# One convolution block computed inside the kv projection, and the follow-up steps moved by a block

### Which function is being tuned?

```python
h = RMSNorm_pre(x) * (1 + scale1) + shift1            # x: 512 tokens x 1024, float32
q_lat, kv_lat, k_rope, z, xBC, dt, gate_a, gate_b = split(h @ w_in)
xs, B, C = split(silu(causal_conv4(xBC)))             # 2048 | 1024 | 1024 channels
A  = MLA(q_lat, kv_lat, k_rope) @ w_o_attn            # latent attention, causal
Bo = SSD(z, xs, B, C, dt) @ w_o_ssm                   # 8 groups, chunked scan
x  = x + gate1 * RMSNorm_post((sigmoid(gate_a) * A + sigmoid(gate_b) * Bo) @ w_out)
x  = x + gate2 * RMSNorm_post2(relu(h2 @ w1)**2 @ w2) # h2: normed, modulated x
```

### What was edited?

Block B0's weight tile is fetched ahead of the modulation tiles and split with kv's. Its product is summed beside kv, chunk by chunk, in a bank of its own (`M2`); the other blocks keep the two banks in turn. To make room, kv's four tiles lie packed in the first three places of the ring. B0's convolution and silu stand ahead of kv's follow-up (`kd`), ScalarE empties kv's banks in the order 2, 3, 0, 1, the pieces of C begin a block later, and the links stand a block later, but for the two of the decays (`dt_own`, `dt_sum`), which stay.

```diff
-    order += [("mm", "ql", 0, 0, 2), ("ev", "ql", 0), ("kd",)]
+    order += [("mm", "ql", 0, 0, 2), ("ev", "ql", 0)]
-    links = [[("fold", "ql", 0)], [("qrms",)], [("qrep",), ("lat_t",)], [("uq",), ("dt_own",)],
-             [("qn_t",), ("dt_sum",), ("qr_t",)], [("uk",), ("kr_t",), ("seg",)]]
+    links = [[], [("fold", "ql", 0)], [("qrms",), ("dt_own",)], [("qrep",), ("lat_t",)], [("uq",), ("dt_sum",)],
+             [("qn_t",), ("qr_t",)], [("uk",), ("kr_t",), ("seg",)]]
...
-                later[1].append(("ct",))
+                later[1].insert(0, ("ct",))
...
-        if fill and filled * Y_FILL < (at + 1) * pieces_in:
+        if at and fill and filled * Y_FILL < (at + 1) * pieces_in:
             filled += 1
             fill_in()
         order.append(("silu", kind, f))
+        if at == 0:
+            order.append(("kd",))
...
-        _units = [("kv", 0, _h, False) for _h in range(KV_UNITS)]
+        _units = [("kv", 0, _h, False) for _h in range(KV_UNITS)] + [("B", 0, 0, False)]
...
-    _to = min(_last + RING - (KV_UNITS - 1 if _s[0] == "kv" else 1), len(SPLITS) - 1)
+    _to = min(_last + RING - (2 if _s[0] == "kv" else 1), len(SPLITS) - 1)
...
+    def pre_bank(n):
+
+        return (W[(n - 1) % 2], w_free[(n - 1) % 2], (n - 1) // 2 + 2) if n else (M2, S["b0_free"], 1)
...
+                    b0 = SPLIT_AT["B", 0, 0]
+                    if k == 0:
+                        lo_ready(pe, b0)
...
+                    for m, (wx, hx) in enumerate(((whi, hhi), (whi, hlo), (wlo, hhi))):
+                        ins = pe.matmul(M2[:, :], half_of(wx, b0, k * P, P), hx[:, k, :], start=k == 0 and m == 0,
+                                        stop=k == KC - 1 and m == 2)
+                    if k == KC - 1:
+                        ins.then_inc(S["w_done"], 1)
...
+                if name == "cw" and u0 == 0:
+                    pe.wait_ge(S["b0_free"], 1)
...
-                for tb in range(TB):
+                for tb in (2, 3, 0, 1):
...
-                for s in range(KV_UNITS):
+                for s in range(EARLY_SPLITS):
                     lo_of(dve, s, S["w_lo"])
```

More of the change, by code:

```diff
@@ L121 @@
 KV_UNITS = KC // KV_ROWS
+KV_LEN = KV_ROWS * KVD
+EARLY_SPLITS = KV_UNITS + 1
 FIRST_ADA = 2 * KC
@@ L228 @@
         _units = [(_s[0], 0, _h, True) for _h in range(2)]
-    elif _s[0] == "pre":
+    elif _s[0] == "pre" and _s != ("pre", "B", 0):
         _units = [(_s[1], _s[2], 0, False)]
@@ L243, in split_of, with split_before, split_at @@
     if step[0] == "kv":
-        return SPLIT_AT["kv", 0, KV_UNITS - 1]
-    if step[0] == "pre":
+        return EARLY_SPLITS - 1
+    if step[0] == "pre" and step != ("pre", "B", 0):
         return SPLIT_AT[step[1], step[2], 0]
     return None
+def split_before(s):
+    if s >= EARLY_SPLITS + RING:
+        return s - RING
+    if s >= EARLY_SPLITS:
+        return [SPLIT_AT["kv", 0, _p] for _p in range(1, KV_UNITS)][s - EARLY_SPLITS] \
+            if s < EARLY_SPLITS + KV_UNITS - 1 else SPLIT_AT["B", 0, 0]
+    return None
+def split_at(s):
+    if STREAM[SPLITS[s]][0] == "kv":
+        return STREAM[SPLITS[s]][2] * KV_LEN
+    return (RING - 1 if s < EARLY_SPLITS else (s - EARLY_SPLITS) % RING) * UNIT
 def of_later_ada(u):
@@ L283 @@
     elif _i < ORDER.index(("kv",)):
-        _to = KV_UNITS - 1
+        _to = EARLY_SPLITS - 1
     SPLIT_BY.append(max(_to, SPLIT_BY[-1] if SPLIT_BY else -1))
@@ L503, in program @@
                  "q_sq", "q_inv", "q_n", "qr_v", "s_neg", "s_exp", "p_norm", "cv_acc", "cv_out",
-                 "cv_tap", "kv_used", "kv_done", "turn_done", "turn_free", "b_own_v", "xdt_v", "xd_v",
+                 "cv_tap", "b0_free", "kv_used", "kv_done", "turn_done", "turn_free", "b_own_v", "xdt_v", "xd_v",
                  "st_done", "st_v", "cb_m",
@@ L547, in unit_len, with half_of @@
         return UNIT_USED.get(STREAM[SPLITS[s]][0], UNIT)
+    def half_of(w, s, c0, n):
+        at = split_at(s) + c0
+        return w[:, :, :].rearrange("p r n -> p (r n)")[:, at:at + n]
     def hi_of(act, s):
         landed(act, SPLITS[s])
-        if s >= RING:
-            used(act, SPLITS[s - RING])
+        if split_before(s) is not None:
+            used(act, SPLITS[split_before(s)])
         n = unit_len(s)
-        act.activation(whi[:, s % RING, 0:n], raw[:, SPLITS[s] % RAW, 0:n], ACT.Copy).then_inc(S["w_hi"], 1)
+        act.activation(half_of(whi, s, 0, n), raw[:, SPLITS[s] % RAW, 0:n], ACT.Copy).then_inc(S["w_hi"], 1)
     def lo_of(eng, s, done):
@@ L558, in lo_of @@
         n = unit_len(s)
-        eng.tensor_tensor(wlo[:, s % RING, 0:n], raw[:, SPLITS[s] % RAW, 0:n],
-                          whi[:, s % RING, 0:n].bitcast(F32), ALU.subtract).then_inc(done, 1)
+        eng.tensor_tensor(half_of(wlo, s, 0, n), raw[:, SPLITS[s] % RAW, 0:n],
+                          half_of(whi, s, 0, n).bitcast(F32), ALU.subtract).then_inc(done, 1)
     def free_a(pe, step, n=0):
@@ L582, in gemm_bank_free @@
         if (name, n) in TAIL_GEMMS:
-            pe.wait_ge(w_free[TAIL_GEMMS.index((name, n)) % 2], len(PRE_ORDER) // 2 + 1)
+            b = TAIL_GEMMS.index((name, n)) % 2
+            pe.wait_ge(w_free[b], (len(PRE_ORDER) - b) // 2 + 1)
         before = [i for i in range(j) if gemm_bank(*GEMM_ORDER[i]) is gemm_bank(name, n)]
@@ L736, in _ @@
                         lo_ready(pe, s)
+                    b0 = SPLIT_AT["B", 0, 0]
+                    if k == 0:
+                        lo_ready(pe, b0)
                     pe.wait_ge(S["h_lo"], k + 1)
-                    at_k = slice(k % KV_ROWS * KVD, (k % KV_ROWS + 1) * KVD)
                     for tb in range(TB):
                         for n, (hx, wx) in enumerate(((hhi, whi), (hhi, wlo), (hlo, whi))):
-                            ins = pe.matmul(outs[tb][:, 0:KVD], hx[:, k, tb * P:(tb + 1) * P], wx[:, s % RING, at_k],
+                            ins = pe.matmul(outs[tb][:, 0:KVD], hx[:, k, tb * P:(tb + 1) * P],
+                                            half_of(wx, s, k % KV_ROWS * KVD, KVD),
                                             start=k == 0 and n == 0, stop=k == KC - 1 and n == 2)
@@ L746, in _ @@
                             ins.then_inc(S["a_done" if tb < 2 else "kv_done"], 1)
-            elif kind == "pre":
+                    for m, (wx, hx) in enumerate(((whi, hhi), (whi, hlo), (wlo, hhi))):
[3 more added lines that the diff above has]
+                        ins.then_inc(S["w_done"], 1)
+            elif kind == "pre" and step != ("pre", "B", 0):
                 s = SPLIT_AT[step[1], step[2], 0]
@@ L750, in _ @@
                 lo_ready(pe, s)
-                pe.wait_ge(w_free[n % 2], n // 2 + 1)
-                out = W[n % 2]
+                out, freed, count = pre_bank(n)
+                pe.wait_ge(freed, count - 1)
                 for k in range(KC):
-                    cols = slice(k * P, (k + 1) * P)
                     for m, (wx, hx) in enumerate(((whi, hhi), (whi, hlo), (wlo, hhi))):
-                        ins = pe.matmul(out[:, :], wx[:, s % RING, cols], hx[:, k, :], start=k == 0 and m == 0,
+                        ins = pe.matmul(out[:, :], half_of(wx, s, k * P, P), hx[:, k, :], start=k == 0 and m == 0,
                                         stop=k == KC - 1 and m == 2)
@@ L1044, in _ @@
                 last = vcol("conv_w", (TAPS - 1) * CONV_BLOCKS + f)
-                act.activation(cv[:, n % CV, :], W[n % 2][:, :], ACT.Identity, scale=last,
+                act.activation(cv[:, n % CV, :], pre_bank(n)[0][:, :], ACT.Identity, scale=last,
                                bias=vcol("conv_b", f)).then_inc(S["cv_acc"], 1)
@@ L1050, in _ @@
                 splits(at)
-                act.wait_ge(w_free[n % 2], n // 2 + 2)
+                _, freed, count = pre_bank(n)
+                act.wait_ge(freed, count)
                 act.activation(cv[:, n % CV, :], cv[:, n % CV, :], ACT.Silu).then_inc(S["cv_out"], 1)
@@ L1277, in _ @@
                 dve.wait_ge(S["cv_acc"], n + 1)
-                place, src = cv[:, n % CV, :], W[n % 2]
+                place, (src, freed, _) = cv[:, n % CV, :], pre_bank(n)
                 for m in range(2 * (TAPS - 1)):
@@ L1286, in _ @@
                                                    place[:, t0:t1], ALU.mult, ALU.add)
-                    ins.then_inc(S["cv_tap"] if m < 2 * (TAPS - 1) - 1 else w_free[n % 2], 1)
+                    ins.then_inc(S["cv_tap"] if m < 2 * (TAPS - 1) - 1 else freed, 1)
                 continue
@@ L1512, in splits @@
             while split[0] <= SPLIT_BY[at]:
-                if split[0] == KV_UNITS:
-                    pool.wait_ge(S["w_lo"], KV_UNITS)
-                if split[0] >= KV_UNITS:
+                if split[0] == EARLY_SPLITS:
+                    pool.wait_ge(S["w_lo"], EARLY_SPLITS)
+                if split[0] >= EARLY_SPLITS:
                     lo_of(pool, split[0], S["w_lo"])
```

### What did one profiled run look like?

How to read it: one execution, slowest core, us unless ns; L and a number is a source line. 1 busy time by engine, 2 the same in 40 slices (tenths; PEclk the granted TensorE clock), 3 DMA queues, 4 the chain that set the end, 5 groups by cost and what they waited for, 6 DMA issues and landing times.

```text
span 450.1 us, 5345 instructions; the slowest of 8 cores (443.1 to 450.1 us)
## 1 busy us (share of the span) xinstructions
PE 403.2 (90%) x1933; PEld 239.8 (53%) x1933; DVE 211.9 (47%) x441; ACT 134.1 (30%) x219; POOL 109.1 (24%) x79
## 2 busy tenths in 40 slices
PE   3347699999889999999999999999999995999974
PEld 1346556647726576766667677774445342333311
DVE  4799153543924756747559689556610113000001
ACT  3655554425162242223233232323121011111000
POOL 0187452414403244333226262101000000000000
PEclk9999989999958999999999999999999996999999
DMA  7999999785635869988789878949998899999992
GB/s 159 330 330 324 322 320 339 241 234 159 188 94 171 268 216 265 283 256 262 244 242 296 246 225 263 290 166 260 332 333 289 256 315 336 333 337 327 329 329 80
DMA packets 33580, 119.13 MB, mean 265 GB/s; under 512 B 3857, under 2 KB 4497, under 8 KB 33554
## 3 DMA queue, kind: packets, MB, share of 16 engines
q1 hardware_dynamic: 33554, 118.78, 84.6%
HBM read 118.51 MB, written 0.26 MB: 264 GB/s over the span
## 4 chain that ended last, share of the span: by engine, by line
PE 64%; issue 17%; DMA 10%; DVE 7%; ACT 1%; POOL 0%; SPq 0%; DVEq 0%; POOLq 0%
PE bank L756 28%; PE bank L817 15%; DMA raw<-in_w 9%; PE bank L776 3%; PE c_ps L769 2%; PE bank L931 2%; PE bank L946 2%; PE bank L881 2%; DVE lat_t L1252 1%; PE bank L790 1%; PE bank L788 1%; DMA con<-in_con 1%; PE bank L932 1%; PE bank L825 1%; DVE raw L1195 1%
## 5 line engine op out<-in xcount | busy, mean ns | idle before, releaser
L756 PE MATMUL bank<-h_parts,whi 128*128 128x512 f32 x384 | 123.2, 403 | 2.7 <-POOL wlo L559 2.7
L559 POOL TENSOR_TENSOR wlo<-raw,whi 128x1024 fp32r<-128x1024 f32 x24 | 62.3, 2595 | 134.9 <-ACT whi L554 134.9
L756 PEld LDWEIGHTS bank<-h_parts,whi 128*128 128x128 f32 x384 | 71.2, 191 | 34.0 <-issue 16.3
L756 PE MATMUL bank<-h_parts,wlo 128*128 128x512 f32 x192 | 75.6, 394 | 0.0
L1285 DVE SCALAR_TENSOR_TENSOR cv<-bank,vec,cv 128x255 f32<-128x255 f32 (+1 forms) x144 | 58.3, 472 | 18.8 <-ACT cv L1045 18.8
L1195 DVE CUSTOM_DVE_ANT_0 raw<-raw,c_rep,vec 128x1024 f32<-128x1024 f32 x32 | 52.1, 1658 | 0.0
L817 PE MATMUL bank<-raw,h_own 128*64 128x512 f32 (+1 forms) x192 | 42.5, 570 | 0.0
L756 PEld LDWEIGHTS bank<-h_parts,wlo 128*128 128x128 f32 x192 | 36.6, 190 | 8.1
L1243 DVE TENSOR_SCALAR ms_own<-bank 128x1 f32<-128x1 f32 x3 | 0.5, 155 | 74.7 <-PE bank L986 74.7
L554 ACT ACTIVATE whi<-raw 128x1024 fp32r<-128x1024 f32 (+1 forms) x28 | 28.3, 1015 | 15.1 <-DMA raw<-in_w 15.0
L1052 ACT ACTIVATE cv<-cv 128x512 f32<-128x512 f32 x24 | 15.2, 633 | 54.9 <-DVE cv L1285 54.9
(11 more groups left out here) (235 smaller groups left out, 501.6 us busy)
## 6 DMA issues: line engine op xcount, KB each, us to landing
raw<-in_w SPq DMA_DIRECT2D x169, 512.0 KB, 9.4
late<-in_w SPq DMA_DIRECT2D x48, 512.0 KB, 17.9
xt<-in_xt SPq DMA_DIRECT2D x4, 512.0 KB, 8.4
raw<-in_w SPq DMA_DIRECT2D x4, 352.0 KB, 11.0
con<-in_con SPq DMA_DIRECT2D x1, 454.0 KB, 18.6
x_own<-in_xo SPq DMA_DIRECT2D x1, 256.0 KB, 17.6
out<-tmp SPq DMA_DIRECT2D x2, 128.0 KB, 1.9
row<-in_row SPq DMA_DIRECT2D x1, 160.0 KB, 17.6
```

The source lines that it names most:

```text
L559: eng.tensor_tensor(wlo[:, s % RING, 0:n], raw[:, SPLITS[s] % RAW, 0:n], whi[:, s % RING, 0:n].bitcast(F32), ALU.subtract).then_inc(done, 1)
L756: ins = pe.matmul(out[:, :], wx[:, s % RING, cols], hx[:, k, :], start=k == 0 and m == 0, stop=k == KC - 1 and m == 2)
```

### How fast was the old version?

| | |
|---|---|
| median of 3 runs | 451.32 us (450.70 to 451.44) |
| profiled execution, its own time | 451.9 us |
| its span on the slowest core | 450.1 us (all cores 443.1 to 450.1) |
| TensorE busy | 403.2 us, 90% |
| VectorE, ScalarE, GpSimd busy | 211.9, 134.1, 109.1 us |
| DMA | 119.13 MB, 265 GB/s in the mean |

### Did it help?

Run time went down by 0.82%.

The changed kernel takes 447.58 us (median of 5 runs, 447.15 to 449.45), against 451.32 us for the kernel before in the same rounds: ratio 0.9918, 95% interval 0.9896 to 0.9941. Forecast were 449.3 us. The profiled execution took 449.45 us itself, with a span of 447.7 us on core 0.

The account below looks back on a forecast made before the run. The prediction took the weight stream and the order in which ScalarE serves its steps as bounds where the change acts. It summed 451.3 - 0.9 - 2.8 + 1.7 = 449.3 us, range 444.5 to 452.8.

Parts of the forecast that it names:

- a pile on VectorE: Middle: decay chain until 108.56, then scaling, C's convolution and a block's convolution in one go; TensorE waits 2.84 us for its end.
- the term of 2.8 us: Middle: with C's work a block behind the decay chain, most of TensorE's 2.84 us wait should go; entered as -2.8 us.
- The half clock behind the wait: Middle: segment sums run at half clock, 7.08 us for eight matmuls; full clock would give up to 3.5 us more, outside the sum.
- The wait for C: Segment sums' block: the first state needs C's result behind a 1.28 us table load and 0.63 us silu; priced at +1.7 us.
- The early stage: From B0 to B1: of B0's 7.4 us and the idle time ahead, little reaches the end; B1 starts near 61.8, gain 0.9 us.
- the wait for X0's tile: ScalarE converts X0's tile, landing near 59.8, before emptying kv's banks, so B1 starts near 61.8 after some 6 us idle.

### Why was the prediction right, and where its sum was not?

- **Main cause, the step order.** The forecast put most of the gain in the middle, where it had TensorE wait 2.84 us for the end of a pile on VectorE: the decay sums, C's convolution and a block's convolution in one go. That held. With only the new step order put into the kernel before, the time fell by 2.2 us (449.15 against 451.37, ratio 0.9947, where the whole change gave 4.1 us on that chip), and the mean span of the cores at a granted clock of 0.955 or more fell by 3.3 us of the 4.5 us that the whole change gave there. With only the fold of C and C's silu moved a block later, such cores fell by 3.4 us on another chip (440.4 against 443.8; the whole new order gave 4.4 us there), and the wait was gone. That run left both steps of the decays in their blocks, while the new order keeps only `dt_sum` there and moves `dt_own` a block earlier, so the gain does not hang on that move. The pile held more than the forecast named: two modulation tiles, 4.5 of its 15.2 us, stood in it too. In the changed kernel the wait went from 2.84 to 0.92 us, not to zero, so the term of 2.8 us measured 1.9.
- **The half clock behind the wait.** The sum left the segment sums at half clock and named up to 3.5 us as a possible bonus. The sum put this term at nothing, and there it failed: from 105 to 145 us the median core lost 6.8 us to the clock before and 4.3 us after, 2.5 us less. The segment sums, eight matmuls, took 7.1 us on seven of the eight cores before; after, they took 4.6 us on three cores and 5.3 to 6.8 us on five. The Trainium skill's page "TensorE: Matmul & The Clock Gate", section "Part 1: The HAM clock gate", has TensorE's clock at 1.2 or 2.4 GHz, by how busy it has been. The trace agrees in its stretches of 0.50 and 1.00 of full speed; why one core falls and its neighbour doesn't, at the same point of the same program, no run here shows. It is not the 2.84 us wait alone: with only C's follow-up moved and the wait gone, three of the eight cores still lost the full clock in the second half of the segment sums, while the five others ran all of them at full clock.
- **The wait for C.** In the new order the segment sums stand in the block of C's silu and of the first state, which needs C; the forecast charged 1.7 us for that. Measured: 0.70 us on the one core that kept the full clock, and no wait on the seven others. The state's eight matmuls need no C and stand ahead of the one that does. They take 1.99 us at full clock and 3.6 to 3.8 us on the other cores, so they cover most or all of the table load and silu. The term was mis-sized because it left this work out. The wait and the clock also trade against each other: from the end of block B2's product to that of B3's, a core without clock loss took 20.8 us and the cores that lost 5.1 us to the clock 24.0 to 24.3 us, so that 5.1 us of clock loss cost about 3.3 us.
- **The early stage.** The forecast was that of the 7.4 us of B0 and the idle time ahead only 0.9 us stay, since ScalarE converts X0's tile before it empties kv's banks, and B1 can only start near 61.8 us. B1 started at 61.3 us on core 4 and 61.9 us in the median, behind just that copy. B1's product ends 4.0 us earlier than before (69.6 against 73.6 us), with a C piece of 2.9 us and a fold of 0.3 us not yet done: 0.8 us. The size held, but its cause is not shown to be the early summing: with the step order alone, B0 still a block of its own, B1's product ended at 69.6 us too, with the same work not yet done, so that the 0.8 us came without it. Here the forecast had luck. Nor is the wait for X0's tile by itself the bound: with one tile less of look-ahead B1's product ended 5.3 us earlier, X0's started 2.1 us earlier, and the cores at a granted clock of 0.955 or more ended at the same 442.5 us.
- **The sum.** Forecast: -0.9 - 2.8 + 1.7 = -2.0 us. Read from the traces, each as a median over the eight cores: -0.8 (early) - 1.0 (all idle time from 105 to 145 us, in which the shorter wait of 1.9 us and small new waits stand together) - 2.5 (clock) = -4.3 us, against 4.9 us between the median cores of the two profiled executions and 3.7 us in the measured medians. The terms overlap, as a core that keeps its clock waits more. The time lies inside the range of 444.5 to 452.8 us, which had room for it; the sum itself gave about half of the gain, as it left out the clock and charged the wait for C too high, while the idle wait shrank 0.9 us less than forecast.
- **What stays open.** On the chip where both ran side by side the changed kernel was 1.9 us faster than the step order alone (447.29 against 449.15; 1.1 us on the cores at 0.955 or more), so the early summing may add that much. Where it would do so was not isolated: by the mean over the eight cores of one trace each, B1's product ended at 69.1 and 69.0 us and the last block's at 296.9 and 297.2 us. The spans of single cores scatter by 9 to 13 us within each kernel, and the time is the slowest of eight.

### What carries over to other kernels?

Where an engine that isn't the bottleneck gets two chains in the same step, look at the step in which they meet, not at its busy share: VectorE was 47% busy overall, and moving one chain by a block was worth 3.4 us on the cores at a granted clock of 0.955 or more. Work taken off the critical engine ahead of a stream that is already saturated can turn mostly into waiting for what the stream or a helper engine brings next; 7.4 us taken off here left 0.8 us, and the reordering alone left as much. When a stretch at half clock stands behind a wait, put it into the sum with a chance of its own: it was worth 2.5 us here, more than the 1.9 us of the wait.

### What did the runs show of the hardware?

- A pair of cores was held to a granted clock of 0.81, a third level beside 0.50 and 1.00, for a long stretch while its neighbours ran at full clock. In the profiled execution of the kernel with C's follow-up moved, cores 2 and 3 ended at 461.5 and 457.6 us, the other six at 436.7 to 441.5 us; on core 2:

```profile
148.00:152.00 4.00, 4.00 (x24) 0.81 0.82 302
200.00:204.00 4.00, 4.00 (x17) 0.81 1.02 291
296.00:300.00 4.00, 4.00 (x24) 1.00 1.00 311
```

  (columns: stretch, length, TensorE busy, granted clock, DMA share, GB/s). The loss from 145 to 300 us is about 28 us on cores 2 and 3 and 0.0 us on the six others.
- The Trainium skill, in the same section of "TensorE: Matmul & The Clock Gate", tells of a peak-current limiter that takes a whole die to 13/16 of the clock, which is 0.81. The level agrees with the rows, though no run shows that it is this limiter; the unit that fell was here a pair of cores (2 and 3, with 0 and 1 of the same die at full clock), not the die.
- In the changed kernel most of VectorE's products of C take 0.69 us each, but one took 2.77 us (at 120.37 us on core 4), beside a GpSimd instruction that reads and writes SBUF at the same time:

```profile
119.68 2.91 POOL L585 TENSOR_TENSOR wlo<-raw,whi 128x1024 fp32r<-128x1024 f32 x1
```

  The Trainium skill's page "SBUF — State Buffer", section "SBUF: two separate sides", has VectorE with two SBUF inputs and GpSimd take one pair of ports in turn, the loser waiting for the whole instruction. The trace agrees: the slow product ends at 123.14 us, 0.55 us after GpSimd's instruction ends at 122.59. The kernel before shows it twice, in the very pile that TensorE waited for: a modulation tile took 3.38 us (at 109.97) where the one ahead of it took 1.28, and a product of C 2.37 us (at 114.08) where the next took 0.68, each beside a low part on GpSimd:

```profile
109.55 2.72 POOL L559 TENSOR_TENSOR wlo<-raw,whi 128x1024 fp32r<-128x1024 f32 x1 [6.21 <-ACT whi L554]
...
113.50 2.39 POOL L559 TENSOR_TENSOR wlo<-raw,whi 128x1024 fp32r<-128x1024 f32 x1
```

  Together that is 3.8 of the pile's 15.2 us. What the wait of 2.84 us would have been without them, no run tested.
